# Gathering the U and V rows of an expert as one row, and summing all V rows on TensorE

## The edit

The U and V tables are laid side by side, so that one indirect DMA brings 8 KB a token (1 MB a pick, 512 of them) into a ring of 8 buffers of 8 KB a partition. A pick's V step follows its U step by 4 picks (LAG), with Gelu and gate for 4 picks at a time (128 of each in place of 32 of 16 picks). A buffer comes free when its V row has been summed. All 512 V rows are summed by TensorE; the VectorE form is gone. To make room, the weight ring has 5 slots of 8 KB a partition in place of 6, with 2 more in the row ring until the gathers begin, and the gain rows of three norms are held as columns and multiplied in after the transposition, by VectorE. The weights are packed so that a partition's part of a load is contiguous. The pacing of picks against dense work takes the counted units of the dense work in place of three constants.

```diff
-NG = 10
-NW = 6
+NG = 8
+NW = 5
+NX = 2
+LAG = 4
...
-            waiting = [("gate", *now)]
...
     def upto(n):
...
+        while at[0] < min(n, len(picks) + LAG):
+            p = at[0]
+            if p < len(picks):
+                put("u", *picks[p])
+            if p % LAG == 0 and p:
+                put("gate", *picks[p - 1][:3], picks[p - 1][3] // LAG)
+            if p >= LAG:
+                put("v", *picks[p - LAG])
             at[0] += 1
...
-    together(16 + 32 * 7, PACE[0], c00, hybrid(1), choose(1, 0))
...
+    for end, dense in ((128, dense[n + 1:] + pieces(hybrid(1), choose(1, 0))), (256, pieces(mla(0), choose(0, 1))),
+                       (384, pieces(mla(1), choose(1, 1)))):
+        together(end - NG, dense)
+        upto(end + LAG)
...
+        flat = [wring[:, 2048 * i:2048 * (i + 1)] for i in range(NW)] + [
+            gring[:, D * i:D * (i + 2)] for i in (9, 11)]
...
+        urow = [gring[:, 2 * D * i:2 * D * i + D] for i in range(NG)]
+        vrow = [gring[:, 2 * D * i + D:2 * D * i + 2 * D] for i in range(NG)]
...
             def expert(l, t, hd, j):
-                if by_vector(j):
-                    return
...
-                pe.e.matmul(ybank[0], d, row[i % NG][:, 0:512], start=first, stop=last)
-                pe.e.matmul(ybank[1], d, row[i % NG][:, 512:1024], start=first, stop=last).then_inc(summed, 1)
+                pe.e.matmul(ybank[0], d, vrow[i % NG][:, 0:512], start=first, stop=last)
+                pe.e.matmul(ybank[1], d, vrow[i % NG][:, 512:1024], start=first, stop=last).then_inc(summed, 1)
...
-            def gate(l, t, hd):
-                c0 = 128 * t + 16 * hd
-                ac.wait_ge(dotted, 16 * round_n[(l, t, hd)])
-                ac.e.activation(acts[:, c0:c0 + 16], acts[:, c0:c0 + 16], ACT.Gelu).then_inc(act_done, 1)
+            def gate(l, t, hd, b):
+                c0 = 128 * t + 16 * hd + LAG * b
+                ac.wait_ge(dotted, LAG * gate_n[(l, t, hd, b)])
+                ac.e.activation(acts[:, c0:c0 + LAG], acts[:, c0:c0 + LAG], ACT.Gelu).then_inc(act_done, 1)
...
-                e.scalar_tensor_tensor(x[t], row[i % NG], acts[:, c:c + 1], x[t], ALU.mult,
-                                       ALU.add).then_inc(row_added, 1)
...
-                for col, w, r0, nk, c0, n in parts:
-                    src = w[r0:r0 + 128 * nk, c0:c0 + n].rearrange("(k p) n -> p k n", p=128)
-                    sp.e.dma_start(slot[s][:, 0:nk, col:col + n], src).then_inc(w_landed[s], 16)
+                at, cols = UNITS[name][n]
+                sp.e.dma_start(flat[s][:, 0:cols], a[name][l, at:at + 128 * cols].rearrange(
+                    "(p c) -> p c", p=128)).then_inc(w_landed[s], 16)
...
-            def gather(kind, table, l, t, hd, j):
+            def gather(l, t, hd, j):
...
+                    gp.wait_ge(summed, sum_n[was])
                 gp.wait_ge(chosen, chosen_n[(t, l, hd // 2)])
-                gp.e.indirect_dma_start(out=row[i % NG], out_offset=None, in_=table,
+                gp.e.indirect_dma_start(out=gring[:, 2 * D * (i % NG):2 * D * (i % NG) + 2 * D], out_offset=None,
+                                        in_=a["peer_uv"],
```

More of the change, by code:

```diff
@@ L39, with places, packed @@
 SPOTS = {0: (0, 512), 512: (1536, 64), 640: (512, 512), 1152: (1664, 64), 1224: (1024, 512), 1736: (1792, 512)}
-def by_vector(j):
-    return j % 4 == 3
+WEIGHTS = {"w_ada": (D, [(512 * i, 512) for i in range(12)]), "w_out": (512, [(0, 512), (512, 512)]),
+           "w_up": (D, [(256 * i, 256) for i in range(11)]), "w_down": (D_FF, [(0, 512), (512, 512)]),
+           "w_in": PROJ["win"], "hyb_w_in_2": PROJ["hyi"], "hyb_w_out_2": PROJ["hyo"], "mla_w_in_2": PROJ["mli"],
+           "mla_w_uq_2": PROJ["muq"], "mla_w_ukv_2": PROJ["mkv"], "mla_w_out_2": PROJ["mlo"], "peer_w_q_2": PROJ["wq"]}
+def places():
+    units = {}
+    for name, (K, cols) in WEIGHTS.items():
+        at, units[name] = 0, {}
+        for c0, n in cols:
+            for k0 in range(0, K // 128, 4):
+                wide = min(4, K // 128 - k0) * (2 * n if name == "w_up" else n)
+                units[name][(c0, k0)] = (at, wide)
+                at += 128 * wide
+    return units
+UNITS = places()
+def packed(name, w):
+    parts = []
+    for (c0, k0), _ in UNITS[name].items():
+        n = dict(WEIGHTS[name][1])[c0]
+        block = w[:, 128 * k0:128 * k0 + 512, :]
+        cols = [block[:, :, c0:c0 + n]]
+        if name == "w_up":
+            cols.append(block[:, :, D_FF + c0:D_FF + c0 + n])
+        unit = np.concatenate(cols, 2)
+        unit = unit.reshape(len(w), -1, 128, unit.shape[2]).transpose(0, 2, 1, 3)
+        parts.append(unit.reshape(len(w), -1))
+    return np.concatenate(parts, 1)
 ROUNDS = [(l, tile, hd) for l in range(2) for tile in range(2) for hd in range(8)]
@@ L92, in order @@
     put("start")
+    put("columns")
     mods = ada()
@@ L194, in choose, with pieces, together @@
         yield from picking
[L196 to L206, removed]
-            waiting = [("gate", *now)]
+    picks = [(*r, j) for r in ROUNDS for j in range(16)]
     at = [0]
     def upto(n):
-        while at[0] < min(n, len(experts)):
-            steps.extend(experts[at[0]])
+        while at[0] < min(n, len(picks) + LAG):
[6 more added lines that the diff above has]
+                put("v", *picks[p - LAG])
             at[0] += 1
-    def together(until, total, *slow):
-        first, spent = at[0], 0.0
-        for gen in slow:
+    def pieces(*gens):
+        n, found = len(steps), []
+        for gen in gens:
             for units in gen:
-                spent += units or 1.0
-                upto(min(until, first + int((until - first) * spent / total)))
+                found.append((steps[n:], units or 1.0))
+                del steps[n:]
+            found.append((steps[n:], 0.0))
+            del steps[n:]
+        return found
+    def together(until, dense):
+        first, spent, total = at[0], 0.0, sum(units for _, units in dense)
+        for part, units in dense:
+            steps.extend(part)
+            spent += units
+            upto(min(until, first + int((until - first) * spent / total)))
         upto(until)
@@ L229, in order @@
         pass
-    c00 = choose(0, 0)
-    while ("pick", 0, 0, 0, 6) not in steps:
-        next(c00)
-    together(16 + 32 * 7, PACE[0], c00, hybrid(1), choose(1, 0))
[L234 to L238, removed]
+    dense = pieces(choose(0, 0))
+    n = next(n for n, (part, _) in enumerate(dense) if ("pick", 0, 0, 0, 6) in part)
+    for part, _ in dense[:n + 1]:
+        steps.extend(part)
+    for end, dense in ((128, dense[n + 1:] + pieces(hybrid(1), choose(1, 0))), (256, pieces(mla(0), choose(0, 1))),
+                       (384, pieces(mla(1), choose(1, 1)))):
+        together(end - NG, dense)
+        upto(end + LAG)
     put("norm", "fin0")
@@ L298, in program @@
                              "gains_free", "ones_ready"))
-        gate_in, chosen, dotted, weighted, y_added, row_added = (
-            sem(n) for n in ("gate_in", "chosen", "dotted", "weighted", "y_added", "row_added"))
+        gate_in, chosen, dotted, weighted, y_added = (
+            sem(n) for n in ("gate_in", "chosen", "dotted", "weighted", "y_added"))
         sq_done, rt_done, exp_done, silu_exp, sin_done, ffn_act, gate_exp, act_done, diag_ready = (
@@ L315, in program @@
         hT = hTs[:, :].rearrange("p (k s) -> p k s", k=8)
-        gain = [gains[:, D * i:D * (i + 1)] for i in range(6)]
+        late = [gains[:, D * i:D * (i + 1)] for i in range(3)]
+        norm_cols = small[:, 368:392]
         cc = tabs[:, 0:224].rearrange("p (t c) -> p t c", t=2)
@@ L319, in program @@
         ybank = [PS[:, 512 * i:512 * (i + 1)] for i in (6, 7)]
-        slot = [wring[:, 2048 * i:2048 * (i + 1)].rearrange("p (k n) -> p k n", n=512) for i in range(NW)]
-        row = [gring[:, D * i:D * (i + 1)] for i in range(NG)]
+        flat = [wring[:, 2048 * i:2048 * (i + 1)] for i in range(NW)] + [
+            gring[:, D * i:D * (i + 2)] for i in (9, 11)]
+        slot = [f.rearrange("p (k n) -> p k n", n=512) for f in flat]
+        urow = [gring[:, 2 * D * i:2 * D * i + D] for i in range(NG)]
+        vrow = [gring[:, 2 * D * i + D:2 * D * i + 2 * D] for i in range(NG)]
+        gain = late + [gring[:, 13 * D:14 * D]]
         cw = keep[:, 0:128]
@@ L333, in program @@
         wp = gring[0:64, 8 * D + 512:8 * D + 768].rearrange("p (g c) -> p g c", g=4)
-        accs = [gain[4][:, 512 * i:512 * i + 512] for i in range(2)]
+        accs = [gring[:, 14 * D + 512 * i:14 * D + 512 * i + 512] for i in range(2)]
         proj = keep[:, 1024:6144].rearrange("p (t c) -> p t c", t=2)
@@ L371, in program @@
         h_n = {s[1]: n for n, s in enumerate((s for s in steps if s[0] == "mod" or (
-            s[0] == "norm" and s[1][0] in "hcm" or s[0] == "norm" and s[1][:3] == "fin")), 1)}
+            s[0] == "norm" and (s[1][0] in "hcm" or s[1][:3] == "fin"))), 1)}
```

(78 more changed lines are left out.)

108 lines of the change are left out of this document (46 added, 62 removed).

## The program it belongs to

```python
def peer_ffn(h, w_q, sub_keys, u_tab, v_tab):      # tables: 16384 experts x 1024, per layer
    ...                                            # per token and head: top 16 of 16384 experts
        g = jax.nn.softmax(top_s, axis=-1)
        u = u_tab[expert]
        act = jax.nn.gelu(jnp.einsum('thkd,td->thk', u, xc).astype(jnp.float32), approximate=False)
        w = (g * act).astype(xc.dtype)
        return jnp.einsum('thk,thkd->td', w, v_tab[expert])
```

## Baseline

| | before |
|---|---|
| time, median of 3 runs | 2249.28 us |
| time of the profiled execution | 2254.94 us |
| its span | 2252.9 us |
| TensorE busy | 1696.2 us (75%) |
| VectorE busy | 1355.5 us (60%) |
| ScalarE busy | 383.6 us (17%) |
| GpSimd busy | 1151.9 us (51%) |
| moved by DMA | 722.88 MB, mean 321 GB/s |
| chain that ended last | PE 45%, POOL 15%, DVE 15%, DMA 14%, issue 7%, ACT 3% |

### Its profile

One profiled execution on the slowest core, in us unless ns is written; L12 is line 12 of the kernel. 1 busy time (PEld: TensorE's weight loads), 2 busy tenths in 40 slices (PEclk: granted clock), 3 DMA queues, 4 the chain that ended last, 5 costly groups with the idle time before them and its releaser, 6 DMA issues.

```text
span 2252.9 us, 15893 instructions
## 1 busy us (share of the span) xinstructions
PE 1696.2 (75%) x4674; PEld 857.1 (38%) x4674; DVE 1355.5 (60%) x3240; ACT 383.6 (17%) x922; POOL 1151.9 (51%) x1028
## 2 busy tenths in 40 slices
PE   3997999998369778775786777668777775567676
PEld 1475886454124334331343333224343332222222
DVE  6654421142896565796546579854575897555654
ACT  1022000122111222211222222111321211111111
POOL 0000000000667566675657667775577677777775
PEclk9968999987689889997899998888899998888888
DMA  9842664374899989997999999999999999999997
GB/s 349 315 148 65 212 219 162 101 246 140 291 332 360 395 312 327 403 387 253 374 380 381 361 404 404 332 353 375 392 347 377 365 344 346 364 388 409 409 409 303
DMA packets 255011, 722.88 MB, mean 321 GB/s; under 512 B 24558, under 2 KB 49742, under 8 KB 254286
## 3 DMA queue, kind: packets, MB, share of 16 engines
q0 software_dynamic: 147456, 536.94, 62.9%
q1 hardware_dynamic: 107470, 184.93, 23.1%
HBM read 720.74 MB, written 1.05 MB: 320 GB/s over the span
## 4 chain that ended last, share of the span: by engine, by line
PE 45%; POOL 15%; DVE 15%; DMA 14%; issue 7%; ACT 3%; SPq 1%; DVEq 0%; ACTq 0%; POOLq 0%
POOL gring L1550 15%; PE PS L555 14%; DMA gring<-in_peer_v_dram,sel_idx 10%; PE PS L737 9%; PE PS L738 8%; PE PS L667 7%; DVE gring L1396 4%; PE PS L498 2%; PE PS L640 2%; DMA gring<-in_peer_u_dram,sel_idx 2%; DMA wring<-in_hyb_w_in_dram 2%; DVE xs L1415 2%; PE PS L604 2%; PE PS L621 1%; ACT diags L971 1%
## 5 line engine op out<-in xcount | busy, mean ns | idle before, releaser
L1550 POOL DMA_INDIRECT gring<-in_peer_u_dram,sel_idx x512 | 577.4, 1128 | 794.8 <-DVE sel_g L1389 573.0
L737 PE MATMUL PS<-gring,diags 128*128 128x512 f32 x768 | 485.0, 718 | 436.1 <-ACT diags L971 227.9
L1396 DVE CUSTOM_DVE_ANT_0 gring<-gring,hs 128x1024 f32<-128x1024 f32 x512 | 619.1, 1222 | 301.6 <-DMA gring<-in_peer_u_dram,sel_idx 300.4
L1550 POOL DMA_INDIRECT gring<-in_peer_v_dram,sel_idx x512 | 574.3, 1122 | 286.9 <-PE PS L738 158.4
L738 PE MATMUL PS<-gring,diags 128*128 128x512 f32 x768 | 453.1, 676 | 0.0
L555 PE MATMUL PS<-wring,hTs 128*128 128x512 f32 (+3 forms) x968 | 414.5, 579 | 12.3 <-DMA wring<-in_hyb_w_in_dram 5.6
L737 PEld LDWEIGHTS PS<-gring,diags 128*128 128x128 f32 x768 | 151.4, 221 | 669.1 <-issue 401.8
L555 PEld LDWEIGHTS PS<-wring,hTs 128*128 128x128 f32 x968 | 182.1, 197 | 226.2 <-issue 223.1
L738 PEld LDWEIGHTS PS<-gring,diags 128*128 128x128 f32 x768 | 169.7, 221 | 229.1 <-issue 229.1
L971 ACT ACTIVATE diags<-consts,acts 128x128 f32<-128x128 f32 x384 | 136.5, 394 | 366.2 <-PE PS L738 325.1
L1415 DVE SCALAR_TENSOR_TENSOR xs<-gring,acts,xs 128x1024 f32<-128x1024 f32 x128 | 164.3, 1283 | 40.1 <-DMA gring<-in_peer_v_dram,sel_idx 33.7
(11 more groups left out here) (178 smaller groups left out, 1119.8 us busy)
## 6 DMA issues: line engine op xcount, KB each, us to landing
wring<-in_peer_w_q_dram SPq DMA_DIRECT2D x32, 1024.0 KB, 14.5
wring<-in_w_ada_dram SPq DMA_DIRECT2D x24, 1024.0 KB, 9.8
wring<-in_w_up_dram SPq DMA_DIRECT2D x44, 512.0 KB, 5.1
wring<-in_hyb_w_in_dram SPq DMA_DIRECT2D x20, 1024.0 KB, 9.9
wring<-in_w_in_dram SPq DMA_DIRECT2D x10, 1024.0 KB, 8.6
wring<-in_w_down_dram SPq DMA_DIRECT2D x10, 1024.0 KB, 5.0
wring<-in_hyb_w_out_dram SPq DMA_DIRECT2D x8, 1024.0 KB, 20.0
gring<-in_peer_u_dram,sel_idx POOLq DMA_INDIRECT x512, 7.0
```

The costliest lines, as they stand in the source:

```text
L737: pe.e.matmul(ybank[0], d, row[i % NG][:, 0:512], start=first, stop=last)
L1396: e.tensor_tensor_reduce(row[i % NG], row[i % NG], h[t], 1.0, 0.0, ALU.mult, ALU.add, acts[:, c:c + 1]).then_inc(dotted, 1)
L1550: gp.e.indirect_dma_start(out=row[i % NG], out_offset=None, in_=table, in_offset=bass.IndirectOffsetOnAxis(ap=sel_idx[:, c:c + 1], axis=0) ...
```

## Measured

Change in run time: +6.6%.

With the change the kernel takes 2401.62 us (median of 10 runs, 2393.48 to 2408.17) against 2251.05 us before (10 runs): a ratio of 1.0661, 95% interval 1.0633 to 1.0689. It is slower by some 150 us.

A forecast was written before the change was run, and what follows sets the result against it. The prediction took the DMA engines to bound the kernel from the twelfth slice on, where the gathers run. Its sum was 2249 - 143 - 10 + 25 = 2121 us, predicted as 2120 us, between 2030 and 2240.

The forecast's parts named there:

- 400 GB/s over the phase: From the twelfth slice on, where gathers run: 596 MB at an estimated 400 GB/s take 1490 us, not 1633, gaining 143 us.
- TensorE's 178 us, of which 25 were to be felt: 128 more V rows at 718 and 676 ns a half add 178 us busy; in-order waiting gives back 25 us.
- VectorE's relief and the 512 gathers saved, off the path: VectorE's lighter work and 512 gathers GpSimd no longer issues were put off the path, with no gain counted.
- 10 us from the first stage: First stage, at 349 and 315 GB/s in its first slices: longer packets may give 10 us.
- The other side, a short lag that leaves each gate uncovered: TensorE may stand some 3 us at each of 128 gates; 384 us uncovered gives near 2260 us; chance of slower 0.19.

## Looking back

### Why the prediction was wrong

**The main cause.** The change ties each U row to its V row in one buffer, and 8 such buffers are too few for a loop that gates four picks at a time behind the dot of a fifth. The fifth row's buffer comes free only with the first V sum of the group before, so a round trip of 12.0 us (sum, issue, landing, dot, gate, sum) brings four picks, and the last stage, with nothing but gathers, dots, gates and sums, went from 322 to 375 us, at 345 GB/s in place of 388. With one more row buffer (and one fewer for weights) and the gates placed ahead of the fifth dot, the rest of the change kept, the round trip brought eight picks in 19.9 us, the last stage took 322 us, and the kernel 2258.1 us, 1.0046 of the kernel before (1.0020 to 1.0071), where the change took 1.0661. That is nearly the whole loss. With one row buffer fewer it took 2642.6 us. GpSimd's total wait for V sums is no measure of the loss: it went from 158.4 to 1241.8 us with the change, and was still 1083.6 us where the loss was gone. Told by buffer, one is in use for at most (buffers x stage time / gathers issued in it), in the last stage 10 x 322/234 = 13.8 us before and 8 x 375/121 = 24.8 us after: 1.8 times as long, with room for eight picks in place of five, 1.6 times as much. The Trainium skill, "Perfetto Trace Analysis", section "Optimization Strategy", says that a gap that keeps repeating on the engine that should be saturated can mean too few buffers. This trace agrees, with DMA shares of 0.86 to 0.90 by stage where there were 0.93 to 1.00.

**The step that failed: "400 GB/s over the phase", a gain of 143 us.** The prediction took the DMA engines as the bound, and reckoned that they would stay as full. With the change the four stages moved 330, 338, 326 and 345 GB/s. It did not ask what frees a row buffer. Before, a U buffer was free after its dot, and the V picks went a whole head behind the U picks, with the gates of that head worked out in one go. Both went with the change, and with them the cover that kept the transfers ahead. The Trainium skill, "DMA: Bandwidth & Descriptors", section "Rules for kernel authors", asks for at least 1 MiB a DMA for full bandwidth. These gathers went from 0.5 to 1 MB, and the runs agree only while buffers come free in time: 421 GB/s with nine buffers and the gates first, against 409 before, but 358 GB/s over 200 us of the same stage with the change as made.

**A second fault in the same step.** The stages with dense work did not run at 400 GB/s even where nearly the whole loss was taken back (nine buffers and the gates first, 2258.1 us). There they moved 342, 372 and 355 GB/s, where before they moved 344, 377 and 361, and lasted 496, 426 and 440 us against 497, 424 and 428. The DMA share there was 0.87 to 0.94 and TensorE was busy 81 to 84% of the time, up from 70 to 75%. The prediction's rate came from a stage that has no dense work. The longer packets did save work: over the whole kernel the packets of the gathers and the weights took 1824 us of the DMA engines' time in that variant and 1937 us before. But that saving of 114 us, not far from the 143 us forecast, was not seen in the time. So, by these shares, something other than the DMA engines set the pace in these stages; what it was in that variant was not isolated.

**TensorE's 178 us, of which 25 were to be felt.** The price was misread: 718 and 676 ns are the means of one matmul record, and each half of a V row takes two (x768 for 384 rows). By the busy time of the two lines before, 485.0 + 453.1 us for 384 rows, 128 more come to 313 us. The two lines rose by 255 us, to 612.4 + 580.9, and TensorE's whole busy time by 206 us. But this was no cause of the loss. Giving every fourth V row back to VectorE, with the one-row gather kept, took TensorE to 1765.0 us busy and the kernel to 2439.3 us, 1.0859 of before: slower than the change. And the variant with nine buffers and the gates first kept TensorE at 1870.1 us busy and came to 1.0046 of before.

**VectorE's relief and the 512 gathers saved, off the path.** Right: VectorE's busy time fell by 142 us and GpSimd's by 601 us, and neither was seen in the time. Gathering U and V apart again, in the same space, doubled GpSimd's work and took only 2272.7 us, 1.0110 of before (1.0061 to 1.0159).

**10 us from the first stage.** Somewhat smaller: the first gather was issued at 566.5 us in place of 573.5, and in the six variants between 0.9 and 7.3 us earlier than before. Whether longer packets did it was not isolated.

**The other side, a short lag that leaves each gate uncovered.** This was the right place, with the wrong mechanism and too low a chance. The prediction had the gate's own length, a dot, a table load and a diagonal, stand in TensorE's way. A load of the Gelu table came with only 47 of the 128 gates, and none is in the part of the last stage shown. What costs is that the gate waits in VectorE's queue for a further row to land, and holds the buffers of four rows meanwhile. TensorE's wait for diagonals, 374.4 us in all, came near the 384 us that this side named, but that says nothing for it: all its idle time just before V sums fell, from 436.1 us (227.9 of it for diagonals) to 397.6. Swapping those two steps alone gave 2323.3 us, 78 us less than the change.

### What to carry to other kernels

Before two loads are joined into one, compare how long each is held: a joined buffer is held from the first need's fetch to the last need's end, so its ring must grow by time held, not by bytes. Then follow one round trip, from the operation that frees a buffer through issue, landing and every step to the next such operation, count how many items it brings, and compare the time for each with what the transfers need (here 2.9 us a pick against some 2.5 us). Look in each engine's queue for a step that needs a later item and stands ahead of one that would free an earlier one; swapping such a pair cost no work here, and gave 78 us of 2402.

### What the hardware showed that was not expected

The time that the gather queue's packets took changes little when a row doubles: 62.9% of 2252.9 us (1417 us) for rows of 4 KB, 58.7% of 2406.6 us (1413 us) for 8 KB, and 59.8% of 2265.7 us (1355 us) for 8 KB with nine buffers and the gates first. Over 200 us of the last stage with the DMA engines full (shares 1.03 and 1.01), the rate rose by 3%, from 409 to 421 GB/s. GpSimd's time for issuing one gather was the same for both sizes, 0.94 us median.

The first V sum after a gap on TensorE was slow in some bursts: 3.8 us in the one at 2311.97 us, with 1.7 us for later ones of the same burst. Two windows of the kernel after, over this burst, show the granted clock (us from the start of the span, busy us of each engine with the number of instructions, granted clock of TensorE, DMA share, GB/s); TensorE had stood idle for 4.2 us before the first:

```profile
core 0: us, PE busy (x) PEld busy (x) DVE busy (x) ACT busy (x) POOL busy (x), PEclk, DMA share, GB/s
2312.00:2315.50 3.50, 3.50 (x4) 1.47 (x5) 1.26 (x3) 0.79 (x3) 0.00 (x0) 0.50 1.01 424
2317.00:2319.00 2.00, 2.00 (x6) 0.95 (x5) 1.06 (x1) 0.00 (x0) 1.20 (x2) 1.00 0.45 78
```

The clock reads 0.50 there, 1.2 GHz, and 1.00, 2.4 GHz, later in the same burst, after the engine had worked through its first sums. Where that happens, the first sum of a burst, which frees the buffer that all wait for, makes the round trip longer. It doesn't happen in every burst: the one before, at 2300.60 us, came after a gap of 2.9 us, and its first sum took 2.0 us at a clock of 1.00. Of the 20 bursts between 2050 and 2280 us, the first product took 2.1 us in seven, after gaps of 2.8 to 5.9 us, and 1.1 us in eight, after gaps of 2.3 to 3.5 us; so the gap alone doesn't tell which it will be.
